# Raw up weights of the next chunk: the load waits for the raw half of their buffer alone

### What does this kernel compute?

```python
def conv_ffn(h, prefix, w_up, conv_w, conv_b, w_down):      # D_MODEL 1024, D_FF 2816
    T = h.shape[1]
    u = h @ w_up                                            # 1024 x 5632, float32
    up = jnp.concatenate([prefix.astype(u.dtype), u], axis=1)
    c = conv_b + sum(conv_w[j] * up[:, j:j + T] for j in range(CONV_W))   # CONV_W 3
    a, g = jnp.split(c, 2, axis=-1)
    return (a * jax.nn.gelu(g)) @ w_down, up[:, T:]
```

### What was edited?

The load of the next chunk's raw weights waited until VectorE had written both low halves of the present chunk. It now waits for the low half of the raw blocks, and for GpSimd's sums of the present chunk, which read the raw slots too. GpSimd's own wait before it writes the next sums into S1 to S4 (`uw_lo` at `2 * (c - 1)` in `up_sums`) stays.

```diff
                         if c + 1 < NCH:
                             if c:
-                                sp.wait_ge(uw_lo, 2 * c)
+                                sp.wait_ge(uw_lo, 2 * c - 1)
+                                sp.wait_ge(f_sums, c)
                             cols = slice((c + 1) * P, (c + 2) * P)
                             sp.dma_start(F[:, A11:A12 + 1].rearrange("p s k n -> p (s k) n"), w_up_v[:, :, 0, cols]).then_inc(f_in, 16)
                             sp.dma_start(F[:, A21], w_up_v[:, 0:4, 1, cols]).then_inc(f_in, 16)
                             sp.dma_start(F[:, A22], w_up_v[:, 4:8, 1, cols]).then_inc(f_in, 16)
```

### What did one profiled run look like?

One profiled execution on the slowest core, in us unless ns is written; L12 is line 12 of the kernel. 1 busy time (PEld: TensorE's weight loads), 2 busy tenths in 40 slices (PEclk: granted clock), 3 DMA queues, 4 the chain that ended last, 5 costly groups with the idle time before them and its releaser, 6 DMA issues. The chain is left out here.

```text
span 1478.6 us, 21899 instructions
## 1 busy us (share of the span) xinstructions
PE 1358.1 (92%) x8208; PEld 674.7 (46%) x8208; DVE 957.9 (65%) x1793; ACT 539.3 (36%) x862; POOL 425.6 (29%) x425
## 2 busy tenths in 40 slices
PE   2699999979899889899998899999999999999986
PEld 1455555545555444345443344444444444444432
DVE  8566766738567647586745687158871588616766
ACT  3312212227566631043223554035530365304522
POOL 6301110134344302323423333013340144201336
PEclk9999999989999988999999899999999999999998
DMA  7111111027677759550003221012310122101202
GB/s 236 43 29 44 35 38 34 11 80 129 125 158 154 145 108 268 171 179 11 8 1 105 72 77 52 1 45 84 86 43 0 58 72 86 43 0 58 72 15 107
DMA packets 183735, 114.05 MB, mean 77 GB/s; under 512 B 83551, under 2 KB 168495, under 8 KB 183367
## 3 DMA queue, kind: packets, MB, share of 16 engines
q1 hardware_dynamic: 183631, 112.65, 28.5%
HBM read 83.77 MB, written 10.15 MB: 64 GB/s over the span
## 5 line engine op out<-in xcount | busy, mean ns | idle before, releaser
L1848 PE MATMUL PS<-all_MT,all_WS 128*128 128x512 f16 x1056 | 241.7, 382 | 12.0 <-ACT ffn_UC L2067 11.6
L1906 PE MATMUL PS<-ffn_WD,ffn_HG 128*128 128x512 f16 x1032 | 225.0, 380 | 1.8 <-DVE all_HRES L2268 1.8
L1848 PE MATMUL PS<-all_HT,all_WS 128*128 128x512 f16 x792 | 181.9, 379 | 6.0 <-PEq L1415 2.8
L477 PE MATMUL PS<-all_WS,all_HT 128*128 128x512 f16 x768 | 172.5, 382 | 4.8 <-SPq L431 4.8
L1848 PEld LDWEIGHTS PS<-all_MT,all_WS 128*128 128x128 f16 x1056 | 103.0, 100 | 136.2 <-ACT ffn_UC L2067 16.5
L1906 PEld LDWEIGHTS PS<-ffn_WD,ffn_HG 128*128 128x128 f16 x1032 | 101.1, 98 | 125.6 <-issue 2.9
L838 PE MATMUL PS<-all_WS,all_HT 128*128 128x384 f16 x768 | 131.6, 329 | 2.8 <-SPq L731 2.8
L2169 DVE SCALAR_TENSOR_TENSOR ffn_C<-ffn_UC,all_CWS,ffn_C 128x511 f32<-128x511 f32 (+1 forms) x132 | 109.4, 829 | 29.7 <-ACT ffn_C L2036 25.3
L1848 PEld LDWEIGHTS PS<-all_HT,all_WS 128*128 128x128 f16 x792 | 75.4, 98 | 99.1 <-ACT ffn_UC L2071 7.1
L2125 POOL TENSOR_TENSOR ffn_HG<-ffn_C,ffn_HG 128x1032 f16<-128x1032 f32 x22 | 62.2, 2829 | 201.7 <-ACT ffn_HG L2010 201.7
L477 PEld LDWEIGHTS PS<-all_WS,all_HT 128*128 128x128 f16 x768 | 75.5, 99 | 90.3 <-SPq L431 5.2
(11 more groups left out here) (268 smaller groups left out, 2223.3 us busy)
## 6 DMA issues: line engine op xcount, KB each, us to landing
all_WS<-in_w_down SPq DMA_DIRECT2D x22, 512.0 KB, 3.3
ffn_F<-in_w_up SPq DMA_DIRECT2D x21, 512.0 KB, 4.0
ffn_F<-in_w_up SPq DMA_DIRECT2D x42, 256.0 KB, 4.6
all_STG<-in_w_in SPq DMA_DIRECT2D x32, 256.0 KB, 3.3
all_STG<-in_w_in SPq DMA_DIRECT2D x32, 192.0 KB, 3.0
samples_KC<-in_cache_k_win SPq DMA_DIRECT2D x24, 256.0 KB, 4.2
all_HRES<-in_x_prompt SPq DMA_DIRECT2D x8, 512.0 KB, 7.8
out<-attention_QKV SPq DMA_DIRECT2D x64, 64.0 KB, 1.6
```

What stands on the lines that cost most here:

```text
L477: mm = nc.tensor.matmul(Z(p, s)[:n], HT[:, a, k, s * P:s * P + n], WS[:, slot, b, k, :], start=(k == 0 and (a, b) == (0, 0)), stop=(k == K ...
L1848: mm = nc.tensor.matmul(out, UW[:, u, a, s, k], rhs(b, k), start=(start and k == ks[0] and (a, b) == (0, 0)), stop=(stop and k == ks[-1] a ...
L1906: mm = nc.tensor.matmul(db[:, half], HG[:, a, l, t * P:(t + 1) * P], WD[:, b, l, half * 512:(half + 1) * 512], start=(l == 0 and (a, b) == ...
```

### How long did it take before?

| | before |
|---|---|
| time, median of 3 runs | 1482.68 us (1481.89 to 1488.26) |
| profiled execution, its own time | 1480.41 us |
| its span | 1478.6 us |
| mean granted TensorE clock | 0.976 |
| PE busy | 1358.1 us (92%) |
| DVE busy | 957.9 us (65%) |
| ACT busy | 539.3 us (36%) |
| POOL busy | 425.6 us (29%) |

### Faster or slower?

The edit saved 0.87% of the run time.

The changed kernel took 1471.42 us (median of 5 runs, 1470.04 to 1476.1); the kernel before, timed with it, 1485.09 us (5 runs, 1481.89 to 1488.26). The ratio is 0.9913, 95% interval 0.9893 to 0.9933, that is about 10 to 16 us less.

The account below looks back on a forecast made before the run. TensorE sets the pace in the feed-forward stage (busy 49.57 of 50 us), so only its waits can be won. 9.2 us in the second chunk plus 1 us later: 1482.7 - 10.2 = 1472.5, plus 1 for contention: 1473.5 us, range 1469.5 to 1480.0.

Parts of the forecast that it names:

- The main cause: Second chunk, snapshot wait at line 2067: late load for chunk 2 stops TensorE 8.3 us; going out early wins 9.2 us.
- stop left about 1.5 us: Second chunk, line 2067: TensorE's wait for the snapshot falls from 8.3 to about 1.5 us.
- fast instead of slow matmuls 2.4 us: Second chunk: the twelve matmuls after the wait take 5.19 us, otherwise 2.75; they give back 2.4 us.
- the other waits at line 2067: Later chunks: TensorE's other waits for this snapshot sum to 3.3 us; loads some 3 us earlier win 1 us.
- The strongest way to the other side: Every chunk: earlier sums beside VectorE's taps slow both; 0.5 us in each of 20 chunks eats the gain, giving 1482.5 us.
- 1 us for contention: Whole kernel: 1 us of the expected gain kept back, moving the forecast from 1472.5 to 1473.5 us.
- The 63% for a gain of over 0.5%: Whole kernel: chance 0.63 of faster by over 0.5%, against 0.34 within 0.5% and 0.03 slower by over 0.5%.

### Why was the prediction right, and where its sizes were off?

**What bounds the stage.** The prediction took TensorE as the engine that sets the pace, so that only its stops can be won. It held. Measured from one sample-sum product of TensorE, which it does once in each chunk, to the next, every interval inside a group is within 0.1 us of 19.35 us after the change, save the first.

**The main cause: one load in the second chunk.** TensorE stood 8.3 us there for a snapshot, ScalarE's copy of a finished product. The prediction followed this stop back through ScalarE's queue and GpSimd's late sums to the load of the next chunk's weights, which waited for a low half that does not touch the weights. With the early load for that chunk alone the kernel took 0.9949 of the time before (about 7.6 us less), and the interval over this stop fell from 30.61 to 19.94 us; with all other loads early and this one late it stayed at 29.70 us. The prediction's numbers for it, with the measured ones shifted by the 4.98 us that the stage starts later: load out at 795.1 (795.15), sums begin near 801.1 (801.54) and end near 807 (806.64), snapshot done near 811.8 (812.03), stop left about 1.5 us (0.78 there, and 1.17 instead of 0.22 at the snapshot before it), fast instead of slow matmuls 2.4 us (5.19 to 2.76). Predicted 9.2 us, measured 8.96.

**The later chunks: right sign, size off by a factor of five.** The step that failed is "the other waits at line 2067 sum to 3.3 us, of which I take 1 us"; no row stood behind that share. The later chunks gave 5.0 us: their excess over 19.35 us fell from 5.23 to 0.22 us, and with only these loads early the kernel took 0.9967 of the time before. Two things were wrong. The named waits undercount: 3.4 us in six places stand against 5.23 us, nearly all of it in ten intervals that were 0.12 to 1.26 us too long. And the way was another one. The prediction named none for these chunks, and the way of the second chunk, late sums that hold ScalarE, is not theirs: from 840 us on gelu, which stands behind ScalarE's copy of the sums, still waited for VectorE in 18 places, 32.8 us in all, and after the change in 5, 12.7 us. GpSimd's sums made VectorE's small sample operations take 654 ns each instead of 243, and these stand directly ahead of the gate taps, gelu and the snapshot that TensorE waits for. When ScalarE's copy of the sums was moved behind gelu and snapshot with the loads as before, the later excess did not fall but rose to 13.4 us. When the sums were held back to the sample operations with the early loads, the excess became 16.05 us; with fills that read nothing in their place, 0.06 us. The loads themselves went out 2.7 to 6.1 us earlier against TensorE, 4.5 on average, where the prediction said some 3.

**The strongest way to the other side.** The prediction feared that the sums, now beside VectorE's taps, would hold those up and eat the gain. The taps were held: 1059 ns on average against 833, 28.4 us of busy time more. But the sample operations gave back 34.6 us. How the two add up shows in one chunk, followed before and after. VectorE's step behind the a half's taps (line 2191) needs TensorE's last product of the chunk; before, it began as that product ended (868.96 and 868.92 us), and after, 1.9 us later than the product's end (866.93 and 865.00), so the held taps did cost time there. The small operations behind it took 0.90 us instead of 5.19, the two-element one among them. So the gate taps began 7.6 us after the chunk's sample-sum product, where they had begun 10.0 us after it, and gelu no longer waited. The fear came true in one place, the second chunk: a tap on two elements took 1.16 us beside a sum, ScalarE's next snapshot came late, and TensorE waited 1.17 us where it had waited 0.22. The prediction held back 1 us for contention without a row for it; that these 0.95 us come so near is luck.

**The sum.** Forecast were 9.2 + 1 us less, and 1 us kept for contention, so 1473.5 us from 1482.68. Within the stage the gain was 8.96 + 5.00 = 13.96 us, and the time 1471.42 us, against 1485.09 us for the kernel before timed with it. The range, 1469.5 to 1480.0, held it. The time came out nearer to the forecast (2.1 us) than the gain did (13.7 us between the medians against 9.2), since the kernel before, timed again, was 2.4 us slower than the time that the forecast started from; that part is chance. The 63% for a gain of over 0.5% went the way the measurement did: its interval, 0.7 to 1.1%, lies clear of that bound.

### What carries over to other kernels?

When a load's wait is loosened, ask not only who waits for the data but also what runs beside the work that they start. In the second chunk the worth of the earlier load, 9.0 us, lay in the data; in the later chunks, 5.0 us, it lay in the place where GpSimd's sums fell, and putting the sums beside VectorE's small operations in nearly every chunk cost more than the whole gain with the loads still early. A stop at the start of a pipeline, before its buffers are a step ahead, can be the largest single one though no later chunk loses more than 1.3 us. And where the bounding engine does the same work in every step, the time from one such step to the next shows more of what it lost than the named waits do.

### What did the runs show of the hardware?

A VectorE operation on 2 to 8 elements was held for as long as a whole GpSimd operation: one on two elements that began 0.05 us after a sum of 1.27 us took 1.25 us, to its end, against 0.15 us with no GpSimd operation beside it. Four on eight elements, each of which reads two operands from SBUF, took 3.94 us beside sums that read two operands from SBUF, 0.75 us with no GpSimd operation beside them, and 0.76 us beside fills that read nothing. The Trainium skill, page "SBUF — State Buffer", section "Who interferes with whom", states that a VectorE instruction with two SBUF inputs contends with a GpSimd instruction that reads SBUF, not with one that only writes; these three numbers agree. The time lost did not grow with the size of the VectorE operation: 1.10 us on two elements, 0.80 us each on eight, and 0.45 us each on the two taps of 511 elements (2.43 us beside sums, 1.53 us for the two at 804.22 us after the change, with none beside them).

TensorE came back slowly from its 8.26 us stop: its next twelve matmuls took 5.19 us. After the stops of 0.78 and 1.17 us twelve took 2.76 us. The same window, before and then after (windows view; length, busy times, granted clock third from the end):

```profile
818.60:823.80 5.20, 5.18 (x16) 1.72 (x20) 2.94 (x2) 1.06 (x1) 3.02 (x1) 0.52 0.15 41
```

```profile
818.60:823.80 5.20, 5.06 (x48) 2.63 (x47) 3.54 (x4) 2.94 (x5) 3.03 (x1) 1.00 0.69 193
```

Before, the stretch behind the stop had a granted clock of 0.52, about the lower level (1.2 of 2.4 GHz), and after the change 1.00. After the 4.57 us stop in the run with ScalarE's order changed, twelve matmuls also took 5.30 us, at a granted clock of 0.50. About 2.4 us of the 8.96 won in the second chunk are this.
